# Twin attention on VectorE: third combination before the key bank's release, output scaling and key rotation earlier, values copied last

## The chip, the cores and the metric

One core of one Trainium2 chip. The metric is the device time of one execution in microseconds, as the median of several runs. The figures from a trace are of one profiled execution.

## What is computed

The reference is two transformer blocks one after the other, on 512 tokens of width 1024, all in fp32. The first block has an mLSTM layer and a grouped-query attention layer. The second has two equal layers, each with three attention branches that are gated and added. The change lies in one of the three, the differential ("twin") attention: 8 heads, each with two queries and two keys of 64 elements.

```python
q = _apply_rope(q.reshape(b, s, DIFF_HEADS, 2, DIFF_D), cos, sin)
k = _apply_rope(k.reshape(b, s, DIFF_HEADS, 2, DIFF_D), cos, sin)
v = v.reshape(b, s, DIFF_HEADS, 2 * DIFF_D)
sc = jnp.einsum('bqhcd,bkhcd->bhcqk', qblk, k).astype(jnp.float32) * scale
p = jax.nn.softmax(sc, axis=-1)
w = (p[:, :, 0] - lambda_full * p[:, :, 1]).astype(v.dtype)
o = jnp.einsum('bhqk,bkhe->bqhe', w, v)
o = _rms(o, subln, 1e-5) * (1.0 - lambda_init)
```

## The kernel before

Activations lie transposed in SBUF: 128 features on the partitions, 512 tokens in the free dimension. Every fp32 matrix product is made of three matmuls (L1138 to L1140): each operand is split into a high part, rounded to fp32r, and a low part, the rest. ScalarE writes the high parts, VectorE subtracts them from the source and writes the low ones. Weights arrive in blocks of 128 x 1024 in two slots: SyncE loads a block, ScalarE rounds it (L370), GpSimd subtracts (L259, four quarters), and SyncE may then load the next into that slot.

The four computing engines run their own programs, written out by hand, and meet at semaphores. TensorE hands its results over in four PSUM banks that are used in a fixed rotation (`Tiles`, L75 to L104). `take` waits until the bank was freed by its user four tiles before; `look` on the other engines waits for the next finished tile, in the same order; `free` (L2004) and `tt_last` (L2007) are how VectorE gives a bank back. The scores lie in the four other banks and have signals of their own.

One head of twin attention (`diff_pe`, L1807) has four tiles of 128 queries, n = 0 to 3. A middle head, 1 to 6, goes on TensorE like this, with the 13 banks taken from the rotation in brackets:

- scores(0) and scores(1), behind `operands_ready`
- projection of the next head's queries (0), square sums of the last head's output (1), transposition of combination 0 (2), scores(2)
- projection of the next head's keys (3), the spread roots with which the last head's output is scaled (4), transposition 1 (5), scores(3)
- the turned product of the queries (6) and of the keys (7), for the rotary embedding
- transposition 2 (8)
- the projection of the next head's values (10), with transposition 3 (9) in its middle
- the output product (11), behind `values_ready` and `low_ready`, and the transposition of the values (12), behind `raw_done`

So the transposition in (8) needs the bank that the scaling of the output frees (4), and the value projection in (10) needs the bank of the first turned product (6).

VectorE (`diff_dve`, L3099 to L3149) does for each n: `maxima`, a reduction over the scores (L3017) that lets ScalarE's two exponentials begin; `combine`, behind `exps_done` (reciprocal, L3025, a small product, a scaling, and L3029), the two softmaxes in one; and `low_weights`, the low part of the transposed weights, the last of which sends `low_ready` (L3044). For the next head it does `raw_taken` (waits for ScalarE's copy and frees the bank, L3046), `turned_part` (the turned product times the sine, frees the bank, L2009), `rotate` (two instructions over X and the signal `turned_ready`, L3054), `low_turned`, and `operands_complete` (L3097). For the head before it does `scale_output` (L3087, one instruction at L1975, then frees the spread roots' bank at L2005 and sends `scaled`) and `low_output`. An instruction issued through `do` is followed by a wait for its own end.

ScalarE (`diff_act`, L991) does the exponentials (L940), copies the projections out of their banks (`take_raw`, L947, each followed by the rounding of a weight block, L370), and writes the high parts: of the transposed weights (L953), of queries and keys (`high_turned`, L959, each behind `turned_ready`), of values and output.

In the first head there is no output to scale. In the last head there is no next head: the first projections are from the memory tokens, there is nothing to turn or rotate, and the scaling already comes right behind the fourth maxima.

Of the kernel before, what the change touches and what calls it, by code (L numbers as in the profile page):

```python
# [74 lines left out]
class Tiles:  # L75
# [18 lines left out]
    def look(self, eng):  # L94

        b = self.at % 4
        self.at += 1
        eng.wait_ge(self.done, self.count.next())
        return b
# [828 lines left out]
def diff_act(act, v, tiles, next_weights, gate_from, counts):  # L928
    psum, X, stage, soft, S0, S1 = (v[n] for n in ("psum", "X", "stage", "soft", "S0", "S1"))
    Hh, Gh, Kh, Qh, Vh = (v[n] for n in ("Hh", "Gh", "Kh", "Qh", "Vh"))  # L930

    def halves(x):
        return x.rearrange("p (a t) -> p a t", t=CTX)

    def exps(n):

        s, j = n % 3, n % 2
        act.wait_ge(v["maxima_ready"], counts.maxima_ready.next())
        for c in range(2):
            last = act.activation(stage[:, s, c * SEQ:(c + 1) * SEQ], psum[:, 4 + 2 * j + c, :], ACT.Exp,  # L940
                                  bias=soft[:, 4 * j + c:4 * j + c + 1], accum_out=soft[:, 4 * j + 2 + c:4 * j + 3 + c])
        last.then_inc(v["exps_done"], 1)

    def take_raw(c, scale=1.0):

        b = tiles.look(act)
        act.activation(X[:, 2 * c:2 * c + 2, 0:CTX], halves(psum[:, b, :]), ACT.Copy, scale=scale).then_inc(v["raw_done"], 1)  # L947
        next_weights()

    def high_weights(qt):  # L950

        b = tiles.look(act)
        act.activation(Hh[:, qt // 2:KT:2, qt % 2 * P:(qt % 2 + 1) * P], psum[:, b, :].rearrange("p (a q) -> p a q", q=P),  # L953
                       ACT.Copy).then_inc(v["high_done"], 1)

    def high_turned(c):

        act.wait_ge(v["turned_ready"], counts.turned_ready.next())
        act.activation(halves((Qh[:], Kh[:, 0:SEQ])[c]), X[:, 2 * c:2 * c + 2, 0:CTX], ACT.Copy).then_inc(v["high_done"], 1)  # L959

    def high_values(b, n=4):
        act.activation(Vh[:, 0:n, :], psum[:, b, 0:n * P].rearrange("p (a d) -> p a d", d=P), ACT.Copy).then_inc(v["high_done"], 1)

    def take_memory(tile):

        b = tiles.look(act)
        act.activation(X[:, tile, 0:CTX], psum[:, b, 0:CTX], ACT.Copy).then_inc(v["raw_done"], 1)
        next_weights()

    def high_memory():  # L970

        act.activation(halves(Qh[:]), X[:, 0:2, 0:CTX], ACT.Copy).then_inc(v["high_done"], 1)
        act.activation(Kh[:, 0:CTX], X[:, 2, 0:CTX], ACT.Copy).then_inc(v["high_done"], 1)

    def output():

        b = tiles.look(act)
        act.activation(S0[:], psum[:, b, :], ACT.Copy)
        act.activation(S1[:], psum[:, b, :], ACT.Square).then_inc(v["output_done"], 1)

    def roots():

        b = tiles.look(act)
        act.activation(soft[:, 8:12], psum[:, b, 0:4], ACT.Sqrt, scale=1.0 / P, bias=v["sc"][:, 61:62]).then_inc(v["roots_done"], 1)

    def high_output(head):

        act.wait_ge(v["scaled"], counts.scaled.next())
        act.activation(Gh[:, head, X0:TOK], S0[:], ACT.Copy).then_inc(v["high_done"], 1)

    for h in range(8):  # L991
        more, before = h < 7, h > 0
        exps(4 * h)
        exps(4 * h + 1)
        if more:
            take_raw(0, 64 ** -0.5)
        else:
            take_memory(2)
            take_memory(6)
        if before:  # L1000
            roots()
        high_weights(0)
        exps(4 * h + 2)
        if more:
            take_raw(1)
        else:
            take_raw(0, P ** -0.5)
        if before:
            tiles.skip(1)
        high_weights(1)  # L1010
        exps(4 * h + 3)
        if more:
            tiles.skip(2)
        high_weights(2)
        if before:
            high_output(h - 1)
        high_weights(3)
        if more:
            high_turned(0)
            take_raw(3)  # L1020
            high_turned(1)
        else:
            high_memory()
            gate_from(tiles.look(act), 1, 0)
            next_weights()
        output()
        if more:
            high_values(tiles.look(act))
    high_values(tiles.look(act), 2)
    b = tiles.look(act)  # L1030
    next_weights()
    roots()
    gate_from(b, 1, 1)
    tiles.skip(1)
    high_output(7)
# [1966 lines left out]
def diff_dve(dve, v, look, free, do, tt, tt_last, ts, stt, tables, neg_lam, gain, gate, for_pe, counts):  # L3002
# [10 lines left out]
    def maxima(n):  # L3013

        j = n % 2
        dve.wait_ge(v["scored"], counts.scored.next(2))
        dve.tensor_reduce(soft[:, 4 * j:4 * j + 2], psum[:, 4 + 2 * j:6 + 2 * j, :], AXX, ALU.max,  # L3017
                          negate=True).then_inc(v["maxima_ready"], 1)

    def combine(n):  # L3020

        s, j = n % 3, n % 2
        dve.wait_ge(v["exps_done"], counts.exps_done.next())
        over = soft[:, 4 * j + 2:4 * j + 4]
        do(dve.reciprocal(over, over))  # L3025
        tt(over[:, 1:2], over[:, 1:2], neg_lam, ALU.mult)
        first, second = stage[:, s, 0:SEQ], stage[:, s, SEQ:2 * SEQ]
        ts(first, first, over[:, 0:1], ALU.mult)
        dve.scalar_tensor_tensor(out=first, in0=second, scalar=over[:, 1:2], in1=first, op0=ALU.mult,  # L3029
                                 op1=ALU.add).then_inc(v["combined"], 1)  # L3030

    def high():
        dve.wait_ge(v["high_done"], counts.high_done.next())

    def low_weights(qt, b):

        high()
        at = (slice(None), slice(qt // 2, KT, 2), slice(qt % 2 * P, (qt % 2 + 1) * P))
        if qt < 3:
            tt_last(b, Hl[at], psum[:, b, :].rearrange("p (a q) -> p a q", q=P), Hh[at].bitcast(F32), ALU.subtract)  # L3040
        else:
            tt(Hl[at], psum[:, b, :].rearrange("p (a q) -> p a q", q=P), Hh[at].bitcast(F32), ALU.subtract)
            free(b)
            dve.sem_inc(v["low_ready"], 1)  # L3044

    def raw_taken(b):  # L3046
        dve.wait_ge(v["raw_done"], counts.raw_done.next())
        free(b)

    def turned_part(b):  # L3050

        tt_last(b, turned, halves(psum[:, b, :]), sinD, ALU.mult)

    def rotate(c):  # L3054

        raw = X[:, 2 * c:2 * c + 2, 0:CTX]
        tt(raw, raw, cosD, ALU.mult)
        tt(raw, raw, turned, ALU.add)
        dve.sem_inc(v["turned_ready"], 1)
# [27 lines left out]
    def scale_output(b):  # L3087
        stt(S0[:], S0[:], gain, psum[:, b, :], ALU.mult, ALU.mult)
        free(b)
        dve.sem_inc(v["scaled"], 1)  # L3090
# [5 lines left out]
    def operands_complete():  # L3096
        dve.sem_inc(v["operands_ready"], 1)  # L3097

    for h in range(8):  # L3099
        more, before = h < 7, h > 0  # L3100
        maxima(4 * h)
        maxima(4 * h + 1)
        combine(4 * h)
        combine(4 * h + 1)
        raw_taken(look())
        if not more:
            raw_taken(look())
        if before:
            diag_of_roots(look())
        low_weights(0, look())  # L3110
        maxima(4 * h + 2)
        raw_taken(look())
        combine(4 * h + 2)
        maxima(4 * h + 3)
        if before:
            spread_bank = look()
        weights_bank = look()
        if more:
            turned_part(look())
        if before:  # L3120
            scale_output(spread_bank)
        low_weights(1, weights_bank)
        combine(4 * h + 3)
        if more:
            key = look()
        low_weights(2, look())
        if more:
            rotate(0)
            turned_part(key)
        if before:  # L3130
            low_output(h - 1)
        if not more:
            for_pe()
        low_weights(3, look())
        if more:
            rotate(1)
            low_turned(0)
            raw_taken(look())
            low_turned(1)
            operands_complete()  # L3140
        else:
            low_memory()
            operands_complete()
            first = gate()
        b = look()
        dve.wait_ge(v["output_done"], counts.output_done.next())
        free(b)
        if more:
            low_values(look())  # L3149
# [287 lines left out]
```

## Time and profile before

| | |
|---|---|
| runs | 4244.4, 4242.52, 4242.63 us |
| median | 4242.63 us |
| profiled execution | 4246.66 us, of which 4243.5 us are the span of the trace |
| TensorE busy | 3966.4 us, 93% of the span |
| VectorE busy | 2086.4 us, 49% |
| ScalarE busy | 1499.5 us, 35% |
| GpSimd busy | 1648.3 us, 39% |
| granted TensorE clock | 0.965 of 2.4 GHz as the mean of the span |
| twin attention | about 2222 to 2483 us and 3348 to 3609 us |

Busy shares are means over stages with different limits. Where TensorE waits inside a stage, the view of the waits names who released it, and the timeline shows what had been under way on the other engines.

### The profile page before, as it was taken

The page shows a single profiled execution, that of the slowest core. Times are in us where ns is not written, and L with a number is a line of the kernel's source. Part 1 is how long each engine was busy: PE and PEld are TensorE (multiplying, and loading weights), DVE is VectorE, ACT ScalarE, POOL GpSimd, SP SyncE. Part 2 cuts the span into 40 slices and gives each one's busy share as a digit, 9 for nine tenths or more (in the row PEclk, how much of TensorE's full clock was granted, in tenths as well). Part 3 has the DMA queues.
Part 4 walks back from the last instruction along what each step waited for, and adds up shares of the span by engine and source line. Part 5 has one row for each costly group of instructions (what it writes and reads, how often), then busy time and mean ns, then how long its engine had stood idle before and what let it go on. Part 6 is the DMA issues. An engine that isn't in the chain of part 4 may idle for free.

```text
span 4243.5 us, 59624 instructions
## 1 busy us (share of the span) xinstructions
PE 3966.4 (93%) x20860; PEld 3355.4 (79%) x20860; DVE 2086.4 (49%) x3372; ACT 1499.5 (35%) x2428; POOL 1648.3 (39%) x2044
## 2 busy tenths in 40 slices
PE   6898988999988979999999999999989999999997
PEld 6787788999977767888676688788876767887886
DVE  5556655223347765235736723533367476235225
ACT  3222222111236543222645534322246455333223
POOL 1111123333321105566243345466532433555565
PEclk9899999999989989999999999999999999999998
DMA  5333211211110002322121122232221211322232
GB/s 185 125 125 125 90 50 50 65 59 62 62 45 26 25 8 95 99 94 95 50 73 52 50 85 95 74 99 94 94 70 36 80 50 55 99 90 80 95 98 90
DMA packets 92746, 328.30 MB, mean 77 GB/s; under 512 B 10240, under 2 KB 12544, under 8 KB 92544
## 3 DMA queue, kind: packets, MB, share of 16 engines
q1 hardware_dynamic: 90928, 323.61, 23.3%
q8 instruction: 137, 2.24, 0.2%
q10 hardware_dynamic: 1616, 1.90, 0.2%
q14 instruction: 65, 0.53, 0.0%
HBM read 323.38 MB, written 2.10 MB: 77 GB/s over the span
## 4 chain that ended last, share of the span: by engine, by line
issue 65%; POOL 35%; POOLq 1%
POOL Wl L259 35%; POOLq L254 0%; POOLq L256 0%; POOLq L259 0%; POOLq L140 0%; POOLq L253 0%; POOLq L3429 0%
## 5 line engine op out<-in xcount | busy, mean ns | idle before, releaser
L259 POOL TENSOR_TENSOR Wl<-raw,Wh 128x256 fp32r<-128x256 f32 x2040 | 1648.1, 838 | 2594.7 <-ACT Wh L370 2594.2
L370 ACT ACTIVATE Wh<-raw 128x1024 fp32r<-128x1024 f32 x510 | 540.0, 1059 | 1697.4 <-PE psum L1140 1662.6
L1138 PE MATMUL psum<-Hh,Wh 128*128 128x512 f32 (+1 forms) x2704 | 1034.4, 383 | 49.6 <-DVEq L2012 18.3
L1139 PE MATMUL psum<-Hl,Wh 128*128 128x512 f32 (+1 forms) x2704 | 1015.4, 376 | 0.0
L1140 PE MATMUL psum<-Hh,Wl 128*128 128x512 f32 (+1 forms) x2704 | 1014.6, 375 | 0.0
L1138 PE MATMUL psum<-Gh,Wh 128*128 128x512 f32 (+3 forms) x2032 | 750.9, 370 | 26.0 <-DVEq L2012 16.3
L1139 PE MATMUL psum<-Gl,Wh 128*128 128x512 f32 (+3 forms) x2032 | 744.6, 366 | 0.0
L1140 PE MATMUL psum<-Gh,Wl 128*128 128x512 f32 (+3 forms) x2032 | 744.4, 366 | 0.0
L1138 PEld LDWEIGHTS psum<-Hh,Wh 128*128 128x128 f32 x2704 | 518.9, 192 | 151.2 <-issue 49.8
L1140 PEld LDWEIGHTS psum<-Hh,Wl 128*128 128x128 f32 x2704 | 517.7, 191 | 71.4
L1139 PEld LDWEIGHTS psum<-Hl,Wh 128*128 128x128 f32 x2704 | 518.8, 192 | 68.5 <-issue 1.6
L1138 PEld LDWEIGHTS psum<-Gh,Wh 128*128 128x128 f32 (+1 forms) x2032 | 382.8, 188 | 86.6 <-DVEq L2012 22.2
L1140 PEld LDWEIGHTS psum<-Gh,Wl 128*128 128x128 f32 (+1 forms) x2032 | 382.6, 188 | 51.4 <-issue 0.2
L1139 PEld LDWEIGHTS psum<-Gl,Wh 128*128 128x128 f32 (+1 forms) x2032 | 383.0, 188 | 50.4 <-issue 0.9
L1969 DVE TENSOR_TENSOR hand<-hand 128x512 f32<-128x512 f32 (+1 forms) x160 | 111.7, 698 | 432.1 <-ACT hand L380 415.1
L2168 DVE SCALAR_TENSOR_TENSOR X<-psum,mod,X 128x256 f32<-128x256 f32 (+1 forms) x160 | 84.5, 549 | 367.7 <-PE psum L1140 366.7
L2164 DVE SCALAR_TENSOR_TENSOR X<-X,psum 128x512 f32<-128x512 f32 x64 | 44.0, 688 | 244.9 <-PE psum L1140 243.9
L2198 DVE TENSOR_TENSOR Gl<-hand,Gh 128x512 fp32r<-128x512 f32 (+1 forms) x160 | 155.4, 971 | 5.5
L1978 DVE CAST Gh<-hand 128x512 fp32r<-128x512 f32 (+1 forms) x160 | 117.7, 736 | 5.5
L1969 DVE TENSOR_TENSOR S<-psum,hand 128x512 f32<-128x512 f32 x32 | 22.1, 692 | 195.7 <-PE psum L1140 195.2
L940 ACT ACTIVATE stage<-psum,soft 128x512 f32<-128x512 f32 x128 | 86.5, 685 | 85.0 <-DVE soft L3017 84.9
L380 ACT ACTIVATE hand<-psum 128x512 f32<-128x512 f32 (+3 forms) x180 | 90.3, 525 | 13.5 <-DVEq L2015 9.6
(345 smaller groups left out, 4746.4 us busy)
## 6 DMA issues: line engine op xcount, KB each, us to landing
raw<-in_wstream SPq DMA_DIRECT2D x510, 512.0 KB, 3.5
stage<-in_ada SPq DMA_DIRECT2D x80, 512.0 KB, 4.3
M<-in_ada SPq DMA_DIRECT2D x16, 512.0 KB, 6.4
X<-in_xT SPq DMA_DIRECT2D x1, 2048.0 KB, 14.6
out<-X SPq DMA_DIRECT2D x8, 256.0 KB, 2.0
X<-in_ctxT SPq DMA_DIRECT2D x1, 1024.0 KB, 9.9
M<-in_memT ACTq DMA_DIRECT2D x1, 1024.0 KB, 5.5
M<-in_axial ACTq DMA_DIRECT2D x1, 512.0 KB, 3.6
```

The costliest lines, as they stand in the source:

```text
L259: pool.tensor_tensor(Wl[:, s, c], raw[:, s, c], Wh[:, s, c].bitcast(F32), ALU.subtract).then_inc(w_low, 1)
L370: act.activation(Wh[:, s], raw[:, s], ACT.Copy).then_inc(v["w_high"], 1)
L380: last = act.activation(hand[p, s, cols], one, func, **k)
L940: last = act.activation(stage[:, s, c * SEQ:(c + 1) * SEQ], psum[:, 4 + 2 * j + c, :], ACT.Exp, bias=soft[:, 4 * j + c:4 * j + c + 1], acc ...
L1138: pe.matmul(dst, a[0], b[0], start=first, stop=False)
L1139: pe.matmul(dst, a[0], b[1], start=False, stop=False)
L1140: return pe.matmul(dst, a[1], b[0], start=False, stop=last)
L1969: do(dve.tensor_tensor(dst, x, y, op))
L1978: do(dve.tensor_copy(dst, x))
L2164: last = dve.scalar_tensor_tensor(out=X[:, m, t0:t0 + n], in0=X[:, m, t0:t0 + n], scalar=1.0, in1=psum[:, b, 0:n], op0=ALU.mult, op1=ALU.add)
L2168: last = dve.scalar_tensor_tensor(out=X[:, m, lo:hi], in0=psum[:, b, lo - t0:hi - t0], scalar=mod[:, part, m, c:c + 1], in1=X[:, m, lo:hi] ...
L2198: do(dve.tensor_tensor(Gl[:, m, t0:t0 + w], r, Gh[:, m, t0:t0 + w].bitcast(F32), ALU.subtract))
```

## The change

On VectorE the third combination goes before `raw_taken`, which waits for ScalarE's copy of the next head's keys and frees their bank. The scaling of the last head's output goes before the turned product of the queries. The rotation of the keys goes before the lowering of the last transposed weights. The freeing of the values' bank goes behind the completion of the operands. On ScalarE the copy of the values, and the weight block that follows it, go behind the keys' high part. No instruction is added or taken away.

```diff
@@ -1017,8 +1017,8 @@
         high_weights(3)
         if more:
             high_turned(0)
+            high_turned(1)
             take_raw(3)
-            high_turned(1)
         else:
             high_memory()
             gate_from(tiles.look(act), 1, 0)
@@ -3109,16 +3109,16 @@
             diag_of_roots(look())
         low_weights(0, look())
         maxima(4 * h + 2)
+        combine(4 * h + 2)
         raw_taken(look())
-        combine(4 * h + 2)
         maxima(4 * h + 3)
         if before:
             spread_bank = look()
         weights_bank = look()
+        if before:
+            scale_output(spread_bank)
         if more:
             turned_part(look())
-        if before:
-            scale_output(spread_bank)
         low_weights(1, weights_bank)
         combine(4 * h + 3)
         if more:
@@ -3131,13 +3131,14 @@
             low_output(h - 1)
         if not more:
             for_pe()
+        if more:
+            rotate(1)
         low_weights(3, look())
         if more:
-            rotate(1)
             low_turned(0)
-            raw_taken(look())
             low_turned(1)
             operands_complete()
+            raw_taken(look())
         else:
             low_memory()
             operands_complete()
```

## Rows read from the trace of the kernel before

**Rows 1.** Windows view, first stage: busy us of each engine, clock, DMA share, GB/s

```profile
2215.00:2495.00 280.00, 264.11 (x1287) 199.85 (x1286) 181.81 (x296) 160.02 (x293) 99.45 (x121) 0.99 0.18 58
```

**Rows 2.** Waits of TensorE, 2215 to 2495: in total, times, longest

```profile
PE psum L1735 <- DVEq L2005: 8.0, 6, 1.3
```

**Rows 3.** Timeline of VectorE in a middle head: start, duration, instruction, idle before

```profile
2297.38 0.17 DVE L3025 RECIPROCAL soft<-soft 128x2 f32<-128x2 f32 x1 [2.55 <-ACT X L947]
...
2299.47 1.21 DVE L3017 TENSOR_REDUCE soft<-psum 128x2 f32<-128x1024 f32 x1
2300.61 0.67 DVE L2009 TENSOR_TENSOR X<-psum,tab 128x512 f32<-128x512 f32 x1
2301.20 0.73 DVE L1975 SCALAR_TENSOR_TENSOR S<-S,sc,psum 128x512 f32<-128x512 f32 x1
2302.18 0.69 DVE L2009 TENSOR_TENSOR Hl<-psum,Hh 128x512 fp32r<-128x512 f32 x1 [0.24 <-DVE S L1975]
...
2307.84 0.69 DVE L1969 TENSOR_TENSOR Hl<-psum,Hh 128x512 fp32r<-128x512 f32 x1
2308.78 0.69 DVE L1969 TENSOR_TENSOR X<-X,tab 128x512 f32<-128x512 f32 x1 [0.24 <-DVE Hl L1969]
...
2310.34 1.25 DVE L1969 TENSOR_TENSOR Ql<-X,Qh 128x512 fp32r<-128x512 f32 x1
```

**Rows 4.** Timeline of TensorE in the same head

```profile
2298.40 0.39 PE L1726 MATMUL psum<-Kh,Ql 64*128 64x512 f32 x2
...
2302.05 0.66 PE L1735 MATMUL psum<-const,stage 128*128 128x128 f32 x4 [1.34 <-DVEq L2005]
2302.46 0.48 PE L1138 MATMUL psum<-Hh,Wh 128*128 128x512 f32 x1
...
2308.83 0.47 PE L1138 MATMUL psum<-Hh,Vh 128*128 128x512 f32 x1 [0.19 <-DVEq L3044]
...
2312.84 0.50 PE L1726 MATMUL psum<-Kh,Qh 64*128 64x512 f32 x2 [0.60 <-DVEq L3097]
```

**Rows 5.** Timeline of ScalarE in the same head

```profile
2296.11 0.20 ACT L940 ACTIVATION_READ_ACCUMULATOR stage<-psum,soft 128x1 f32 x1
2296.65 0.60 ACT L947 ACTIVATE X<-psum 128x512 f32<-128x512 f32 x1 [0.34 <-PE psum L1140]
```

**Rows 6.** Timeline of GpSimd in the same head

```profile
2310.31 3.71 POOL L259 TENSOR_TENSOR Wl<-raw,Wh 128x256 fp32r<-128x256 f32 x4 [8.81 <-ACT Wh L370]
```

**Rows 7.** Timelines of TensorE and VectorE in the stage's first head

```profile
2221.79 0.40 PE L1726 MATMUL psum<-Kh,Ql 64*128 64x512 f32 x2
...
2222.36 2.36 DVE L3017 TENSOR_REDUCE soft<-psum 128x2 f32<-128x1024 f32 x2 [0.34 <-PE psum L1726]
...
2236.50 0.40 PE L1726 MATMUL psum<-Kh,Ql 64*128 64x512 f32 x2
...
2238.42 1.21 DVE L3017 TENSOR_REDUCE soft<-psum 128x2 f32<-128x1024 f32 x1
...
2245.50 0.68 DVE L1969 TENSOR_TENSOR Hl<-psum,Hh 128x512 fp32r<-128x512 f32 x1
...
2246.48 0.47 PE L1138 MATMUL psum<-Hh,Vh 128*128 128x512 f32 x1
...
2249.93 0.50 PE L1726 MATMUL psum<-Kh,Qh 64*128 64x512 f32 x2
```

**Rows 8.** The stage's last head: timelines, and the windows view (clock third from last)

```profile
2455.72 0.39 PE L1726 MATMUL psum<-Kh,Ql 64*128 64x512 f32 x2
...
2456.79 1.21 DVE L3017 TENSOR_REDUCE soft<-psum 128x2 f32<-128x1024 f32 x1
...
2457.01 0.63 PE L1735 MATMUL psum<-const,stage 128*128 128x128 f32 x4 [0.90 <-DVE stage L3029]
2458.77 0.58 PE L1138 MATMUL psum<-Hh,Wh 128*128 128x512 f32 x1 [1.12 <-DVEq L2005]
...
2458.50:2463.00 4.50, 4.23 (x12) 3.33 (x13) 3.54 (x8) 1.99 (x6) 0.32 (x1) 0.62 0.40 117
```

## The prediction

> **What bounds the kernel now.** I began with the windows view of one twin-attention stage [rows 1]: TensorE is busy for 264.11 of 280 us, VectorE for 182 and ScalarE for 160. So TensorE's order sets the time, and only what moves TensorE's starts counts. The largest of its waits in that stage [rows 2] comes six times, once in each middle head, 1.3 us each: for the freeing of a bank (L2005). The two stages run the same code, so the sum over the kernel is two times that over a stage.
>
> Then I laid the engines' timelines of one middle head beside each other [rows 3 to 6]. TensorE's third transposition starts at 2302.05 after 1.34 us idle; the bank it takes is the one that the output scaling (2301.20) frees. The value projection follows at 2302.46, the output product at 2308.83 after 0.19 us idle behind L3044, which is VectorE's last lowering of weights, and the next head's scores at 2312.84, behind L3097 [rows 4]. On VectorE the third combination starts at 2297.38, released by ScalarE's copy of the key bank [rows 3], though its exponentials were out at 2296.11 + 0.20 = 2296.31 [rows 5]. So the chain runs: combination, fourth maxima, turned product, scaling, lowerings, rotation.
>
> **The change, part by part**, in the clock of that head. TensorE is not held between the scores of this head and 2300.71 (2302.05 less 1.34), so its times up to there stay.
>
> *Combination ahead of the bank's release.* It can start at about 2296.34 instead of 2297.38. From its start to the fourth maxima is 2299.47 - 2297.38 = 2.09 us, so the maxima could start at 2298.43; they then wait for the scores, whose last matmul starts at 2298.40. In the stage's first head the maxima start 0.57 us after the start of the matmul that releases them (2221.79 and 2222.36) [rows 7], which gives 2298.97: 0.50 us earlier than now. The key bank is freed after the combination, at about 2298.4 instead of 2297.4; it is taken again only by the turned product of the keys, four banks on, which TensorE issues behind the scores of 2298.40 and the queries' product. I cost that at nothing; if the cover were gone it could cost 1 us at most, the length of the delay.
>
> *Scaling ahead of the turned product.* From the maxima's start to the next instruction is 1.14 us, from the turned product to the scaling 0.59, from the scaling to what follows 0.98 [rows 3]. The scaling then starts at 2298.97 + 1.14 = 2300.11 and TensorE, 0.85 us behind its start as now (2301.20 to 2302.05), can transpose at 2300.96: 1.09 us earlier. But the value projection needs the bank that the turned product frees. That product starts at 2300.11 + 0.98 = 2301.09 and is done 0.67 us later, so the projection starts at about 2301.82, not at 2302.46. The wait moves from one bank to the other and 0.64 us is left of the gain. Of the pair swapped the length is the same (0.59 + 0.98), so all behind it on VectorE is 0.50 us earlier.
>
> *Key rotation ahead of the last lowering.* The rotation is two products and its signal, 2310.34 - 2308.78 = 1.56 us [rows 3]. It now stands between turned product and last lowering, so that lowering starts at 2307.84 - 0.50 + 1.56 = 2308.90. TensorE's output product waits for it and starts 0.99 us after it (2307.84 to 2308.83), so at 2309.89: 1.06 us later than now. The value projection ended at 2308.83 - 0.19 - 0.64 = 2308.00, so TensorE stalls 1.9 us here, where it stalled 0.19. This is what is late next.
>
> *Values copied last.* From output product to scores with no wait between is 2249.93 - 2246.48 = 3.45 us [rows 7]. The scores come at 2309.89 + 3.45 = 2313.34 if the operands are there. Now they follow the last lowering's start by 2312.84 - 2307.84 = 5.00 us, with the rotation in it; without it 3.44, so 2312.34. They are there, and the 0.60 us wait is gone. The head ends at 2313.34 against 2312.84: 0.50 us later. ScalarE's copy of the values waits until the key's high part is written, about 0.7 us later than now, and with it go, in its queue, the conversion of the next weight block, GpSimd's four subtractions and SyncE's next load. GpSimd stands idle for 8.81 us before them [rows 6], and the block is wanted only by the next head's second projection: nothing. The freeing of the value bank comes behind the operands; that bank is taken again by the next head's square sums, behind a whole projection: nothing. VectorE's start on the next head is about 0.5 us later against TensorE, as it is in the head after the first, whose later times do not differ for it.
>
> *First head* (no scaling, no output lowering): the maxima can start at 2236.50 + 0.57 = 2237.07 instead of 2238.42, and the last lowering at 2245.50 - 1.35 + 1.56 = 2245.71. TensorE's output product already follows that lowering by 0.98 (2246.48) [rows 7]. So +0.2 us.
>
> *Last head*: nothing is rotated and scaling already stands first. The maxima start at 2455.72 + 0.57 = 2456.29 instead of 2456.79, and the projection that waits for the scaled bank at 2458.27 instead of 2458.77: -0.5 us. Behind its stalls of 0.90 and 1.12 us the granted clock falls to 1.2 GHz for a part of 4.5 us whose mean is 0.62 of 2.4 GHz [rows 8], which cost 4.5 x 0.38 = 1.7 us. The first of these stalls waits for the third combination, which comes earlier here too; the second grows by less than the first shrinks. The stalls of 1.34 us in the middle heads leave the stage's mean clock at 0.99 [rows 1], and the last head alone explains the missing hundredth, so I take the fall as avoided: -1.7. Its bounds are 0 and 1.7 for each stage.
>
> *Sum.* Twelve middle heads x 0.50 = +6.0; two first heads +0.4; two last heads x (-0.5 - 1.7) = -4.4. Together +2.0 us. The profiled execution took 4246.66 us, 4.0 above the median of 4242.63; the sum is a difference within one execution and I add it to the median: **4244.6 us**. If the falls in the last heads stay it is 4248.0.
>
> **Clock, row and rule.** The new stall of 1.9 us lies between dense matmuls. [Rows 8] show a fall after 0.90 + 1.12 us with one short transposition between, the stalls of 1.34 us show none, so 1.9 us lies in between, nearer to the fall. The Trainium skill, in "TensorE: Matmul & The Clock Gate", section "HAM oscillation — how this bites in real kernels", blames only idle gaps longer than any forecast here; the section "A second HAM failure mode: psum-queue depth-cycling" says that frequent short idles between groups of matmuls can do it too. By the first nothing is added to the sum, and by the second this change would be slower than its stalls alone; the row of the last head speaks for the second.
>
> **Rivals.** *Slower: the clock.* Place: the stall before the output product in 12 middle heads. Price: 1.7 us for each fall [rows 8]. It decides from four falls on (2.0 + 4 x 1.7 = 8.8 us). Against: most of what lies around the stall is dense. With six falls the time is 4242.6 + 2.0 + 10.2 = 4254.8. Chance 0.16.
>
> *Slower: the combination gains nothing*, because the third exponentials and not the key copy release it. Then VectorE is 1.56 us later at every output product: (1.56 - 0.56) x 12 + 1.5 x 2 = 15 us, 4257.6. (0.56 is the part that takes the place of the wait for operands.) Against: the 0.9 us between the exponentials' end and the copy's [rows 5]. Chance 0.04. That is also how the change would fail to do what it says.
>
> *Faster: the last lowering is hidden.* If TensorE did not wait for it, the projection ends at 2308.00 and the scores start 3.45 us on, at 2311.45: 1.39 us x 12, with 1.0 x 2 and 4.4 from the end heads about -23 us, 4219.5. Against: TensorE already waits 0.19 us there with the lowering 1.06 us earlier [rows 4]. Chance 0.04.
>
> **How the numbers follow.** About 0.2% (8.5 us) is what a measurement of this kernel can tell from no change. My forecast (4244.6, or up to 4248.0 with the falls in the last heads) has 0.76 and lies within it. Slower by more has 0.16 + 0.04 = 0.20, faster by more 0.04. The range runs from 4240.0 (0.3 us less stall in each head, and 1 us for the spread of runs) to 4254.5, nearly six falls.
>
> **What would show it.** Right: the wait of L1735 on L2005 nearly gone; a wait of the value projection on the turned product, about 0.4 us; a wait of L1138 on L3044 near 1.9 us, 12 times; none of L1726 on L3097; middle heads 31.9 us long, 0.5 more than now; the third combination's start not released by X; the granted clock at 2.4 GHz in the last heads. Wrong: middle heads shorter than now, output products without a wait, or 1.2 GHz after several output stalls.

## The result, and the profile after

| | before | changed |
|---|---|---|
| median of 8 runs | 4242.58 us | 4254.91 us |
| lowest to highest | 4237.8 to 4244.4 | 4247.3 to 4258.19 |
| profiled execution | 4246.66 us, span 4243.5 | 4257.87 us, span 4255.8 |

The ratio is 1.0028 with a 95% interval of 1.0019 to 1.0036: the changed kernel is slower by 12 us, more than the 0.2% within which I had forecast it. The median lies 0.4 us above the range.

The waits of TensorE in the first twin stage of the changed kernel (total, times, longest):

```profile
PE psum L1138 <- DVEq L3044: 13.0, 7, 1.9
PE psum L1138 <- DVEq L2005: 1.5, 1, 1.5
PE psum L1138 <- DVE X L2009: 1.3, 6, 0.2
```

This answers to [rows 2]. The six waits of L1735 for the scaled bank are gone, and so are those of L1726 for the operands (L3097); the L2005 line that is left is one wait in the last head. In their place stands one wait per head for the last lowering, 1.9 us in each of the middle heads. VectorE in the third head (index 2) of the changed kernel, answering to [rows 3] (start, duration, instruction, idle before):

```profile
2297.85 1.23 DVE L3017 TENSOR_REDUCE soft<-psum 128x2 f32<-128x1024 f32 x1 [0.87 <-PE psum L1726]
2298.99 0.74 DVE L1975 SCALAR_TENSOR_TENSOR S<-S,sc,psum 128x512 f32<-128x512 f32 x1
2299.97 0.69 DVE L2009 TENSOR_TENSOR X<-psum,tab 128x512 f32<-128x512 f32 x1 [0.24 <-DVE S L1975]
...
2305.51 0.68 DVE L1969 TENSOR_TENSOR Gl<-S,Gh 128x512 fp32r<-128x512 f32 x1
2306.23 0.69 DVE L1969 TENSOR_TENSOR X<-X,tab 128x512 f32<-128x512 f32 x1
2306.95 0.69 DVE L1969 TENSOR_TENSOR X<-X 128x512 f32<-128x512 f32 x1
2307.87 0.69 DVE L1969 TENSOR_TENSOR Hl<-psum,Hh 128x512 fp32r<-128x512 f32 x1 [0.22 <-DVE X L1969]
2308.80 0.69 DVE L1969 TENSOR_TENSOR Ql<-X,Qh 128x512 fp32r<-128x512 f32 x1 [0.24 <-DVE Hl L1969]
```

The fourth maxima now wait for the scores and not for the third combination. From them to the last lowering is 10.02 us, with the rotation in between, where it was 8.37 us. TensorE in that head, answering to [rows 4]:

```profile
2299.85 0.66 PE L1735 MATMUL psum<-const,stage 128*128 128x128 f32 x4
2300.72 0.50 PE L1138 MATMUL psum<-Hh,Wh 128*128 128x512 f32 x1 [0.22 <-DVE X L2009]
...
2308.86 0.47 PE L1138 MATMUL psum<-Hh,Vh 128*128 128x512 f32 x1 [1.93 <-DVEq L3044]
...
2312.23 0.49 PE L1726 MATMUL psum<-Kh,Qh 64*128 64x512 f32 x2
```

That is what the steps of the forecast say. The other part of the loss shows when the heads are laid side by side. VectorE's first two maxima of heads 2, 3, 4 and 5:

```profile
2282.71 2.35 DVE L3017 TENSOR_REDUCE soft<-psum 128x2 f32<-128x1024 f32 x2 [0.24 <-DVE Vl L1969]
...
2314.52 2.35 DVE L3017 TENSOR_REDUCE soft<-psum 128x2 f32<-128x1024 f32 x2 [0.24 <-DVE Vl L1969]
...
2347.89 2.35 DVE L3017 TENSOR_REDUCE soft<-psum 128x2 f32<-128x1024 f32 x2 [0.24 <-DVE Vl L1969]
...
2379.69 2.35 DVE L3017 TENSOR_REDUCE soft<-psum 128x2 f32<-128x1024 f32 x2 [0.24 <-DVE Vl L1969]
```

Head 2 takes 31.81 us, head 3 takes 33.37, head 4 takes 31.80. All twelve middle heads of the profiled execution are of one kind or the other, six of each; the long ones are heads 3, 5 and 6 of each stage. In the long ones the steps behind the stall are slow. TensorE in head 3:

```profile
2340.66 0.47 PE L1138 MATMUL psum<-Hh,Vh 128*128 128x512 f32 x1 [1.91 <-DVEq L3044]
2341.43 0.49 PE L1138 MATMUL psum<-Hh,Vh 128*128 128x512 f32 x1
2342.58 0.63 PE L1138 MATMUL psum<-Hh,Vh 128*128 128x512 f32 x1
2343.86 0.63 PE L1138 MATMUL psum<-Hh,Vh 128*128 128x512 f32 x1
```

The windows view of the changed kernel, from the stall on in head 2 and in head 3 (busy us of TensorE, its weight loads, VectorE, ScalarE and GpSimd, then the granted clock as a share of 2.4 GHz, the DMA share and GB/s):

```profile
2307.00:2313.50 6.50, 4.64 (x28) 3.72 (x28) 2.72 (x4) 3.64 (x6) 3.00 (x4) 1.00 0.00 0
2339.00:2345.50 6.50, 4.84 (x16) 3.74 (x16) 2.53 (x4) 2.29 (x4) 2.99 (x4) 0.74 0.00 0
```

A step of the output product takes 0.69 us in head 2 and 1.28 us in head 3, and the mean granted clock of the stretch is 0.74 instead of 1.00: for a part of it the clock stood at 1.2 GHz instead of 2.4. This is what is called a fall below. The two heads have practically the same stall.

### The profile page after: what moved, and what is told of

Same layout as the page of the kernel before. It is cut to its first block, busy times and chain, and to the rows that moved or that the text cites. A ratio compares the mean times of both kernels' runs of the same rounds, so it can differ in the third digit from the quotient of the medians.

```text
span 4255.8 us, 59624 instructions
## 1 busy us (share of the span) xinstructions
PE 3980.1 (94%) x20860; PEld 3365.5 (79%) x20860; DVE 2067.9 (49%) x3372; ACT 1498.6 (35%) x2428; POOL 1631.3 (38%) x2044
## 4 chain that ended last, share of the span: by engine, by line
issue 65%; POOL 34%; POOLq 1%
POOL Wl L259 34%; POOLq L254 0%; POOLq L256 0%; POOLq L259 0%; POOLq L140 0%; POOLq L253 0%; POOLq L3430 0%
## 5 line engine op out<-in xcount | busy, mean ns | idle before, releaser
L259 POOL TENSOR_TENSOR Wl<-raw,Wh 128x256 fp32r<-128x256 f32 x2040 | 1631.1, 830 | 2624.0 <-ACT Wh L370 2623.5
```

What stands on the lines that cost most here:

```text
L259: pool.tensor_tensor(Wl[:, s, c], raw[:, s, c], Wh[:, s, c].bitcast(F32), ALU.subtract).then_inc(w_low, 1)
```

## The experiments

Every kernel was timed against the kernel before on the same chip, so the ratios compare better with one another than the medians do: the kernel before had 4242.40, 4241.82 and 4243.55 us in the three sets of experiments. "Heads" are middle heads, measured from scores to scores in the one profiled execution.

| kernel | median, us | ratio to before (95%) | heads, us |
|---|---|---|---|
| changed | 4254.91 | 1.0028 (1.0019 to 1.0036) | 31.81, half of them 33.4 |
| rotation back | 4224.72 | 0.9958 (0.9945 to 0.9972) | 30.17 |
| three fills | 4249.54 | 1.0015 (1.0006 to 1.0024) | 32.23 |
| combination and values | 4222.7 | 0.9955 (0.9941 to 0.9968) | 30.17 |
| rotation alone | 4270.75 | 1.0067 (1.0053 to 1.008) | 32.4, seven of 34.0 |
| combination alone | 4230.72 | 0.9973 (0.9962 to 0.9984) | 30.8 |
| values alone | 4237.27 | 0.9987 (0.9978 to 0.9996) | 30.74 |
| scaling alone | 4242.89 | 1.0001 (0.9992 to 1.001) | 31.32 |
| two fills | 4246.4 | 1.0005 (0.9996 to 1.0015) | 31.80 |
| scaling before the maxima | 4217.38 | 0.9939 (0.9924 to 0.9953) | 29.65 |

### The rotation back behind the last lowering

```diff
-        if more:
-            rotate(1)
         low_weights(3, look())
         if more:
+            rotate(1)
             low_turned(0)
             low_turned(1)
```

> The changed kernel with the key rotation back behind the last lowering; the other moves stay. Theory (the rotation makes the output product wait, the waits then bring the clock down): the last lowering comes 1.6 us earlier in each head, the output product waits 0.2 to 0.4 us instead of 1.93, no fall of the clock in the middle heads, middle heads about 30.3 us long (31.81 in the changed kernel, 31.40 before); 4222 to 4226 us. Rival (scaling ahead of the turned product is what delays): heads stay near 31.8 us, 4250 us or more.

4224.72 us, heads of 30.17 us, none long. The waits of TensorE in its first twin stage:

```profile
PE psum L1138 <- DVEq L3044: 1.6, 6, 0.3
PE psum L1138 <- DVEq L2005: 1.5, 1, 1.5
PE psum L1138 <- DVE X L2009: 1.3, 6, 0.2
```

Only the first line differs from the changed kernel, 1.6 us for 13.0. One move of four carries the whole loss: with it undone, the other three gain 18 us against the kernel before. The rival, that the scaling's place delays, falls.

### Extra matmuls in the stall

The extra products are of constants, into the bank that the output product has already taken and then overwrites.

```diff
+    fill = v["const"][:, 0:4 * P]
...
-    def output():
+    def output(fills=0):

         b = tiles.take(pe)
+        for _ in range(fills):
+            pe.matmul(psum[:, b, :], ones, fill, start=True, stop=True)
         pe.wait_ge(v["values_ready"], counts.values_ready.next())
...
-        output()
+        output(3 if more and before else 0)
```

> The changed kernel, with three extra matmuls of constants into the output's own bank ahead of the output product's waits, in the middle heads; the real product then overwrites the bank. They fill some 1.5 us of the 1.93 us in which TensorE waits anyway. Theory (the clock falls because TensorE stands still there): heads stay 31.8 us long, none of 33.4 us, the falls inside the middle heads are gone, 4245 to 4249 us. Rival (the falls come from something else in the head, or the long heads have another cause): three or so heads of 33.4 us remain in each stage, 4250 to 4258 us.

In the profiled execution no middle head had a fall of the clock, but three products overran the stall, so the heads took 32.2 us. The median, 4249.54 us, is 0.5 us above the range expected for the theory and 0.5 us below the rival's, so by number alone it decides nothing; twelve overruns of 0.42 us (5 us) account for the height, and by the heads the rival is wrong. A second kernel has two fills (`output(2 if more and before else 0)`).

> The changed kernel with two extra matmuls of constants instead of three ahead of the output product's waits in the middle heads. With three, each took about 0.8 us, so they overran the stall by 0.42 us (heads of 32.2 us) and no clock fell inside a middle head. Two fit into the stall of 1.93 us. Theory (standing still there brings the clock down): heads 31.8 us, none of 33.4, 12 x 0.42 = 5 us less than with three: 4243 to 4247 us, 8 to 12 us below the changed kernel. Rival (a stall that is part filled still lets the clock fall): some heads of 33.4 us, 4250 us or more.

4246.4 us. TensorE in head 4 with two fills (each of them is shown as two passes; L3047 and L1755 are L3044 and the new line in this file):

```profile
2333.76 1.88 PE L1755 MATMUL psum<-const 128*128 128x512 f32 x4
2335.83 0.47 PE L1138 MATMUL psum<-Hh,Vh 128*128 128x512 f32 x1 [0.20 <-DVEq L3047]
2336.61 0.39 PE L1138 MATMUL psum<-Hh,Vh 128*128 128x512 f32 x1
```

and the windows view from the stall on in heads 3 and 4:

```profile
2333.00:2339.50 6.50, 6.30 (x27) 4.14 (x27) 3.63 (x6) 2.70 (x5) 2.64 (x4) 1.00 0.00 1
2365.00:2371.50 6.50, 6.33 (x28) 4.16 (x28) 3.46 (x5) 2.89 (x5) 2.84 (x4) 1.00 0.01 3
```

All twelve heads take 31.78 to 31.81 us, the length of a short head in the changed kernel. More work in the same stall made the kernel 8.5 us faster by the medians, and 9.5 us with each taken against the kernel before on its own chip; six falls at 1.58 us are 9.5 us. So the long heads came from TensorE standing still there, and the clock is what carried the cost. The heads are those of one execution of each filled kernel, and both were among the fastest of theirs (4241.42 and 4239.38 us, 7 to 8 us below the median); that the other executions had no falls either rests on the medians.

### Two of the four moves

The kernel before with the third combination ahead of `raw_taken`, and the values last on both engines; scaling and rotation as before.

```diff
         maxima(4 * h + 2)
+        combine(4 * h + 2)
         raw_taken(look())
-        combine(4 * h + 2)
...
             low_turned(0)
-            raw_taken(look())
             low_turned(1)
             operands_complete()
+            raw_taken(look())
...
             high_turned(0)
+            high_turned(1)
             take_raw(3)
-            high_turned(1)
```

> The kernel before with two of the four moves: the third combination ahead of the key bank's release, and the values copied last on both engines. The scaling stays behind the turned product and the rotation behind the last lowering. Theory (the scaling's place is worth nothing, since the value projection waits for the turned product just as long): the same as with the scaling moved, middle heads about 30.3 us, 4222 to 4226 us. Rival (the scaling's move gives the 0.64 us by which the value projection came forward): heads about 30.9 us, 4230 us.

4222.7 us, heads of 30.17: the same as with the scaling moved. TensorE in one of its heads:

```profile
2295.42 0.66 PE L1735 MATMUL psum<-const,stage 128*128 128x128 f32 x4 [0.74 <-DVEq L2005]
...
2302.20 0.47 PE L1138 MATMUL psum<-Hh,Vh 128*128 128x512 f32 x1 [0.15 <-DVEq L3044]
```

The stall before the transposition is back, at 0.74 us, and that before the output product is 0.15 us, where it was 0.28 with the scaling moved: the order of the two instructions shares out one wait between two places.

### Each move alone

Each of these is the kernel before with that part of the diff alone. The rotation:

> The kernel before with the key rotation alone ahead of the last lowering. Theory: the output product comes 1.56 us later and takes the place of the 0.56 us wait for operands: middle heads 32.4 us long where the clock does not fall (31.40 before), stall before the output product about 1.75 us, some heads 1.6 us longer still by a fall of the clock; 4257 to 4268 us. Rival (VectorE has slack there): heads 31.4 us, 4243 us.

4270.75 us, 2.8 above the range. The heads are 32.40 us where the clock holds, with 1.8 us of stall before the output product. Seven of the twelve are 1.6 us longer, more than I had put into the sum, and the first heads are 1.5 us longer than before. The combination:

> The kernel before with the third combination alone ahead of the key bank's release. Theory: VectorE is 0.50 us earlier from the fourth maxima on, so middle heads are 30.9 us long (31.40 before), the wait of the transposition for the scaled bank is 0.84 us instead of 1.34 and the wait for operands stays near 0.6 us; first head 1.1 us shorter, last head shorter by 0.5 us and by the fall of the clock: 4229 to 4233 us. Rival (the bank's release is not what held it): 4243 us.

4230.72 us, heads of 30.8. VectorE in one of its heads:

```profile
2292.51 0.17 DVE L3025 RECIPROCAL soft<-soft 128x2 f32<-128x2 f32 x1 [1.51 <-ACT stage L940]
2295.05 1.23 DVE L3017 TENSOR_REDUCE soft<-psum 128x2 f32<-128x1024 f32 x1 [0.87 <-PE psum L1726]
```

The combination is released by the exponentials, and VectorE then has 0.87 us to spare before the scores. The values last:

> The kernel before with the values copied last alone, on both engines. Theory: the weight block's subtractions on GpSimd start later and no longer overlap the lowering of the queries (1.25 us falls to 0.69), so the operands are complete 0.56 us earlier and the wait of 0.60 us before the scores is gone: middle heads 30.8 to 30.9 us, 4235 to 4237 us. Rival (nothing but the order of signals changes): 31.4 us, 4243 us.

4237.27 us, 0.3 above the range, heads of 30.74. VectorE, and behind it GpSimd, in one of its heads:

```profile
2309.88 0.69 DVE L1969 TENSOR_TENSOR Ql<-X,Qh 128x512 fp32r<-128x512 f32 x1
2310.61 0.69 DVE L1969 TENSOR_TENSOR Kl<-X,Kh 128x512 fp32r<-128x512 f32 x1
```

```profile
2311.97 0.74 POOL L259 TENSOR_TENSOR Wl<-raw,Wh 128x256 fp32r<-128x256 f32 x1 [10.93 <-ACT Wh L370]
```

GpSimd begins after both lowerings are over, and its first subtraction, cut off here by the end of the view, shows 0.74 us. Before, the lowering of the queries took 1.25 us with GpSimd at work from 2310.31 [rows 3, 6], and that of the keys, in the same head, 0.97 us. In all 14 heads of the kernel before that have a next head, the lowering of the keys ran inside GpSimd's subtractions and took 0.97 us; here no lowering of queries or keys meets them, and none takes more than 0.69 us. Twelve heads 0.66 us shorter would be 7.9 us; the medians show 4.6, with an interval of 1.7 to 9.3. The scaling:

> The kernel before with the output scaling alone ahead of the turned product. Theory: the transposition starts 0.59 us earlier but the value projection, now waiting for the turned product, only 0.1 us earlier; the output product still waits for the last lowering, whose place is the same; heads 31.4 us, 4240 to 4244 us. Rival (the freed bank is the bound): heads 30.8 us, 4236 us or less.

4242.89 us, heads of 31.32: nothing that the medians can tell from zero, as forecast. TensorE in one of its heads:

```profile
2299.09 0.66 PE L1735 MATMUL psum<-const,stage 128*128 128x128 f32 x4 [0.74 <-DVEq L2005]
2299.97 0.50 PE L1138 MATMUL psum<-Hh,Wh 128*128 128x512 f32 x1 [0.22 <-DVE X L2009]
...
2306.48 0.47 PE L1138 MATMUL psum<-Hh,Vh 128*128 128x512 f32 x1 [0.28 <-DVEq L3044]
...
2310.40 0.50 PE L1726 MATMUL psum<-Kh,Qh 64*128 64x512 f32 x2 [0.52 <-DVEq L3097]
```

The single effects, each against the kernel before on its chip, are -11.1, -4.6, +1.1 and +28.4 us. Their sum, +13.8, is near the +12.3 of the whole change, but that is in part chance, since the moves don't simply add: combination and values make -15.7 as singles and -19.7 together, the 0.66 us of the values are not to be had behind a late output product, and the rotation costs 28 us in the kernel before and 30 us on top of the other three.

### The scaling where VectorE has time

In the kernel with two moves, VectorE waits 0.85 us before the fourth maxima of a middle head. The scaling takes 0.98 us from its start to the next instruction.

```diff
         raw_taken(look())
+        if before:
+            scale_output(look())
         maxima(4 * h + 3)
-        if before:
-            spread_bank = look()
         weights_bank = look()
         if more:
             turned_part(look())
-        if before:
-            scale_output(spread_bank)
```

> The combination moved and the values copied last, the rotation left behind the last lowering, and the output scaling put ahead of the fourth maxima, where VectorE stands still for 0.87 us waiting for the scores. Theory: the scaling is hidden there, so the turned product, the lowerings and the output scaling's bank all come 0.6 to 1.0 us earlier; the waits of the value projection and of the output product, 0.22 and 0.27 us in a middle head, go, and so does the 1.5 us in the last head: middle heads 29.6 to 29.8 us (30.16 now), 4213 to 4217 us. Rival (the maxima come later for the scaling, and the exponentials with them): heads 30.2 us or more, 4222 us or more.

4217.38 us, 0.6% below the kernel before and 0.4 us above the range expected. VectorE in one of its heads:

```profile
2290.41 0.74 DVE L1975 SCALAR_TENSOR_TENSOR S<-S,sc,psum 128x512 f32<-128x512 f32 x1
2291.40 1.22 DVE L3017 TENSOR_REDUCE soft<-psum 128x2 f32<-128x1024 f32 x1 [0.24 <-PE psum L1726]
2292.54 0.68 DVE L2009 TENSOR_TENSOR X<-psum,tab 128x512 f32<-128x512 f32 x1
```

and TensorE:

```profile
2293.03 0.60 PE L1735 MATMUL psum<-const,stage 128*128 128x128 f32 x4
2293.39 0.47 PE L1138 MATMUL psum<-Hh,Wh 128*128 128x512 f32 x1
...
2300.19 0.47 PE L1138 MATMUL psum<-Hh,Vh 128*128 128x512 f32 x1 [0.60 <-DVEq L3044]
```

The maxima come at the same place behind the scores, and transposition and value projection follow without a wait. Two expectations missed. The wait before the output product did not go but grew to 0.60 us, as TensorE came forward by more than the last lowering did. And in the last head the 1.5 us gave way to 1.27 us before the fourth transposition, for the fourth combination. The heads are nevertheless 0.52 us shorter than with the scaling behind the maxima.

## Why the prediction was right in its steps and wrong in its choice

**The combination**: right. It starts when the exponentials are out, and the maxima wait for the scores. They start 0.46 us after the last matmul of the scores starts (2297.39 and 2297.85), where I took 0.57.

**Scaling and turned product**: right. The transposition's wait went, the value projection waits 0.22 us for the turned product (0.4 forecast), and alone the move is worth nothing that can be measured.

**The rotation**: right in place and size. From the maxima to the last lowering 1.65 us more (forecast 1.56), a stall of 1.93 us (forecast 1.9).

**Values last**: right. The wait for the operands is gone. What I missed is the second effect, the lowering beside GpSimd (1.25 us against 0.69): I had put GpSimd's later start at nothing. Alone the move gains 4.6 us; in the changed kernel TensorE is late by the output product and does not wait for the operands in any case.

**The middle heads**: 31.81 us where the clock holds, +0.40 against +0.50; from output product to scores it was 3.37 us, not 3.45. **First heads**: +0.1 against +0.2. **Last heads**: -2.2 us each as forecast. The stall before the value projection is one of 1.47 us and no fall follows it:

```profile
2463.50:2468.00 4.50, 4.13 (x20) 3.46 (x21) 3.64 (x8) 2.72 (x8) 0.56 (x1) 1.00 0.39 117
```

Against the 0.62 of [rows 8] this is the row that shows it. But I had read [rows 8] as surer than it is. Four kernels keep the two stalls of 0.9 and 1.1 us in their last heads: in the kernel before and with the scaling alone the clock fell there in both stages, with the values alone and with the rotation alone in the first stage only. That is six times of eight. In the seven kernels with the combination moved, where one stall of 1.3 to 1.5 us is left, it never fell there.

Taken from start to start in the two profiled executions, these terms make +4.9 - 4.4 = +0.5 us (+2.0 forecast). The rest of the 12.4 us by which the last group of matmuls starts later: six long heads at 1.58 us = +9.5; +1.8 and +1.95 behind the two twin attention stages, for which the forecast had no term; and -1.4 us from ahead of the first stage, where the two kernels are equal. Behind each stage about 1.0 us is a fall of the clock some 190 us on, which the kernel before does not have, and the rest a stretch at 1.2 GHz that both kernels have and that lasts longer in the changed one (a mean of 0.72 against 0.77 from 2715 to 2745 us).

**The step that failed** is the one on the clock. I had the rival in full (its place, 1.7 us a fall, four falls to decide, 4254.8 us with six) and gave it 0.16, and took "nothing" for the likeliest because most of what lies around the stall is dense. There were six falls in the profiled execution at 1.58 us. That my 4254.8 us for six falls and the median, 4254.9, lie together is in part luck: the other terms came to 0.5 us and not 2.0, a fall cost 1.58 us and not 1.7, and the +3.75 us behind the stages and the -1.4 us ahead of them, which I did not have, make up the difference. My own reading said that 1.9 us was nearer to the stalls that bring a fall than to those that don't, and I did not let it decide. In hindsight the clock should have been the likeliest case. Of the two sections of the Trainium skill's page "TensorE: Matmul & The Clock Gate" that I had weighed against each other, the one on short idles between groups ("A second HAM failure mode: psum-queue depth-cycling") fits this trace better: stalls of 1.9 us in dense work, shorter than what the other section blames, were followed by a fall in half of the heads, and filled they were not. It speaks of frequent idles, though, and here there is one such stall in each head of 31.8 us; no run shows how often they have to come.

The rival in which the combination gains nothing is refuted by its own experiment (-11 us), the one in which the last lowering is hidden by the 1.93 us row.

How many falls the other executions of the changed kernel had is not known: only one was profiled, and the mean granted clocks of the others don't order with their times (0.959 at 4247.3 us, 0.963 at 4258.2). Their spread of 11 us is no sign of it either, for the kernel before spread over 12.6 us in one set of 15 runs. In the profiled executions of the eleven kernels the scores of the first twin stage start between 2210.2 and 2221.2 us, and all of them run the same program up to there.

## What to carry to other kernels

Moving work ahead on an engine moves whatever it is put before backwards: ask for each such instruction who waits for it, and whether that wait was already at zero. Here one instruction pair of 1.56 us in front of a lowering for which TensorE already waited cost 28 us by itself. A short stall of TensorE inside dense work has two prices, its own length and, at times, the clock behind it. In the twin stages of these traces the single stalls of up to 1.6 us were followed by no fall, and those of 1.8 to 2.2 us before the output product by 13 falls in 24 middle heads. A forecast of such a stall should carry a share of a fall as a term of its sum, and not as a rival alone. When a stall can't be removed, filling it with harmless matmuls can be faster than leaving it, as long as they fit. Put moved work where its engine stands idle waiting for the bottleneck, as the scaling before the maxima, not where it merely comes earlier.

## What the hardware showed that was not expected

The same stall is followed by a fall at one time and not at another. Heads 2 and 3 of the changed kernel have 1.93 and 1.91 us, and only the second falls. Behind the branch sums, some 190 us after each twin stage, a stall of 1.97 us stands in all eleven kernels, at an instruction that no edit touches. TensorE in the kernel before, then in the changed one:

```profile
2671.65 0.50 PE L1138 MATMUL psum<-Gh,Wh 128*128 128x512 f32 x1 [1.97 <-DVE Gl L2635]
2672.79 0.50 PE L1138 MATMUL psum<-Gh,Wh 128*128 128x512 f32 x1 [0.17 <-DVE Gl L2635]
```

```profile
2675.19 0.50 PE L1138 MATMUL psum<-Gh,Wh 128*128 128x512 f32 x1 [1.97 <-DVE Gl L2635]
2676.33 0.80 PE L1138 MATMUL psum<-Gh,Wh 128*128 128x512 f32 x1 [0.18 <-DVE Gl L2635]
```

The second pair has the slow matmul. Over the 22 passages of this place in the eleven profiled executions the clock fell 7 times: twice each in the changed kernel and in the one with the scaling before the maxima, once each with the rotation back, with two moves and with the values alone. A fall costs about 1.0 us here. What decides between the two outcomes is not shown by any run. It does bound how finely single executions of this kernel can be compared: edits elsewhere come with a few us from this place and from others like it.
